# State space and convolution products moved from GpSimd to VectorE, ScalarE and TensorE; inputs fetched two chunks ahead; three projections' norms taken tile by tile

### Which function is being tuned?

```python
def rms_norm(x, g):                                   # ahead of the attention's projection
    y = xf * lax.rsqrt(jnp.mean(xf * xf, axis=-1, keepdims=True) + NORM_EPS)
    return (y * g).astype(x.dtype)
...
def long_conv(z, k_fft):                              # per feature, over the sequence
    Z = jnp.fft.rfft(z, n=2 * T, axis=1)
    return jnp.fft.irfft(Z * k_fft[None], n=2 * T, axis=1)[:, :T]
...
def _ssd_scan(x, dt, a_neg, bm, cm):                  # 32 heads of 64 in 4 groups, 8 chunks of 128 rows
    xf = (x * dt[..., None])
    decay = jnp.where(causal, jnp.exp(jnp.where(causal, seg, 0.0)), 0.0)
    cb = jnp.einsum('bclgn,bcsgn->bcgls', cc, bc)
    y_diag = jnp.einsum('bcghls,bcsghp->bclghp', cb[:, :, :, None] * decay, xf)
    states = jnp.einsum('bclgn,bclghp->bcghpn', bc, xf * decay_states[..., None])
    def step(h, inp):
        dec, st = inp
        return h * dec[..., None, None] + st, h
    _, prev = lax.scan(step, h0, ...)
    y_off = jnp.einsum('bclgn,bcghpn->bclghp', cc, prev) * jnp.exp(cs)[..., None]
    return y_diag + y_off
...
y = _ssd_scan(xs, dt, a_neg, bm, cm) + d_skip[:, None] * xs
y = y * jax.nn.silu(z)                                # then an rms norm over each group of 512
```

### Which lines change?

1. phase_conv: forward_pool is gone. VectorE makes the fourth product itself and waits for its own write before the next, and forms all six sums Y.
2. Turned: the root is taken per tile (Square, Sqrt, reciprocal, scale). In ScalarE's order hi of a tile stands behind the Square and Sqrt of the next one. The first weight block is issued after the fourth tile of x, ahead of the other four and of the constants; its halves are made after the fourth tile (in phase_ssd_in ScalarE and GpSimd make them first).
3. phase_ssd, transfers: xb in a ring of three, two chunks ahead; z in a ring of two, one ahead; the store of chunk c-1 follows the fetches.
4. phase_ssd, products: xf and xd are scaled by VectorE, a group of 512 columns at a time, three groups ahead, in single buffers; the state decays on VectorE. The skip term is no longer added: TensorE multiplies xb by diagonal blocks `skip` (made once by GpSimd) into the same bank as y, 4 products of 128 columns, and the 8 of y are 64 wide.
5. phase_ssd, order: the next chunk's blocks are transposed in groups of two, two and one at groups 0, 1 and 2, ahead of the step's products; the finished rows are scaled by ScalarE at group 1 (norm_a) and turned back at groups 2 and 3; std stands at group 3.

```diff
             e.dma_start(self.x[t % nx][:], self.src[t * 128:(t + 1) * 128, :]).then_inc(*self.x_in[t % nx].dma())
+            if t == 3:
+                between(e)
...
+    def stats(self, e, t):
+        st = self.st
+        e.wait_ge(*self.x_in[t].landed(1))
+        if t:
+            e.wait_ge(*self.x_sq.at(t))
+        e.activation(self.junk[:], self.x[t][:], ACT.Square, accum_out=st[:, 0, t:t + 1]).then_inc(*self.x_sq.inc())
+        e.wait_ge(*self.x_sq.now())
+        e.activation(st[:, 1, t:t + 1], st[:, 0, t:t + 1], ACT.Sqrt, bias=self.P.eps6, scale=1.0 / D).then_inc(*self.x_rms.inc())
...
     def scale(self, e, t):
         x, r = self.x[t][:], self.st[:, 2, t:t + 1]
+        e.wait_ge(*self.x_rms.at(t + 1))
+        e.reciprocal(r, self.st[:, 1, t:t + 1]).then_inc(*self.P.dve.inc())
+        e.wait_ge(*self.P.dve.now())
...
-    def scalar(self, e):
+    def scalar(self, e, between):
+        if not self.norm:
+            between(e)
+        for t in range(self.nt):
+            if self.norm:
+                self.stats(e, t)
+                if t == 3:
+                    between(e)
+                if t:
+                    self.hi(e, t - 1)
+            else:
+                self.hi(e, t)
         if self.norm:
-            self.stats(e)
-        for t in range(self.nt):
-            self.hi(e, t)
+            self.hi(e, self.nt - 1)
...
         e.tensor_tensor(pb, fa, kb, ALU.mult)
-        e.wait_ge(*f_g0.at(n + 1))
+        e.tensor_tensor(x[:], fb, kb, ALU.mult).then_inc(*dve.inc())
+        e.wait_ge(*dve.now())
         e.tensor_tensor(fb, fb, ka, ALU.mult).then_inc(*f_g3.inc())
...
+        e.tensor_tensor(Yv[:, 0], L[:, 0:4:2, :], L[:, 1:4:2, :], ALU.add)
+        e.tensor_tensor(Yv[:, 2], L[:, 0:4:2, :], L[:, 1:4:2, :], ALU.subtract)
         e.tensor_tensor(Yv[:, 1, 0], L[:, 4, :], L[:, 7, :], ALU.add)
         e.tensor_tensor(Yv[:, 3, 0], L[:, 4, :], L[:, 7, :], ALU.subtract)
         e.tensor_tensor(Yv[:, 1, 1], L[:, 6, :], L[:, 5, :], ALU.subtract)
         e.tensor_tensor(Yv[:, 3, 1], L[:, 6, :], L[:, 5, :], ALU.add).then_inc(*f_yv.inc())
-    def forward_pool(e, n):
...
     def sync(e):
-        tr.load(e)
-        for b in range(3):
+        tr.load(e, lambda e: W.load(e, 0))
+        for b in (1, 2):
             W.load(e, b)
...
-        tr.vector(e)
-        W.lo(e, 0)
+        tr.vector(e, lambda e: W.lo(e, 0))
...
+        tr.scalar(e, lambda e: W.hi(e, 0))
+        for b in range(1, 6):
...
     def sync(e):
-        tr.load(e)
+        tr.load(e, lambda e: W.load(e, 0))
         e.dma_start(cw[:], conv_w.rearrange("j (k p) -> p j k", p=128), allow_slow_non_contiguous=True
                     ).then_inc(*c_in.dma())
         e.dma_start(cb[:], col(conv_b), allow_slow_non_contiguous=True).then_inc(*c_in.dma())
-        W.loads(e)
+        for b in range(1, len(W.srcs)):
+            W.load(e, b)
...
-    xb, rr = P.ring("xb", 2, [128, 24, 128]), P.ring("rows", 2, [128, 32, 128])
-    zt, xs = P.sb("z", [128, 2048]), P.sb("xs", [128, 2048])
-    xf, xd, xk = (P.ring(n, 2, [128, 2048]) for n in ("xf", "xd", "xk"))
+    xb, rr = P.ring("xb", 3, [128, 24, 128]), P.ring("rows", 2, [128, 32, 128])
+    zt, xs = P.ring("z", 2, [128, 2048]), P.ring("xs", 2, [128, 2048])
+    xf, xd = P.sb("xf", [128, 2048]), P.sb("xd", [128, 2048])
+    skip = P.sb("skip", [128, 16, 128])
...
         fetch_x(e, 0)
+        fetch_x(e, 1)
         e.wait_ge(*c_tv.at(1))
         e.dma_start(csD.rearrange("(i p) l -> p i l", p=128), csT[:]).then_inc(*cs_out.dma())
         fetch_rows(e, 0)
+        fetch_z(e, 0)
         for c in range(8):
-            if c:
-                e.wait_ge(*y_gate.at(4 * c))
-            e.dma_start(zt[:], zD[c * 128:(c + 1) * 128, :]).then_inc(*z_in.dma())
             if c < 7:
-                fetch_x(e, c + 1)
                 fetch_rows(e, c + 1)
+                fetch_z(e, c + 1)
+            if c < 6:
+                fetch_x(e, c + 2)
             if c:
                 store(e, c - 1)
         store(e, 7)
     def fetch_x(e, c):
+        if c >= 3:
+            e.wait_ge(*y_mm.at(4 * (c - 2)))
+        e.dma_start(xb[c % 3][:], xbcD[:, c * 128:(c + 1) * 128].rearrange("(k p) t -> p k t", p=128)
+                    ).then_inc(*x_in[c % 3].dma())
+    def fetch_z(e, c):
         if c >= 2:
-            e.wait_ge(*y_mm.at(4 * (c - 1)))
-        e.dma_start(xb[c % 2][:], xbcD[:, c * 128:(c + 1) * 128].rearrange("(k p) t -> p k t", p=128)
-                    ).then_inc(*x_in[c % 2].dma())
+            e.wait_ge(*y_gate.at(4 * (c - 1)))
+        e.dma_start(zt[c % 2][:], zD[c * 128:(c + 1) * 128, :]).then_inc(*z_in[c % 2].dma())
...
         e.wait_ge(*w_v.at(n + 1))
         if n >= 2:
             e.wait_ge(*y_add.at(n - 1))
-        for h in range(8):
-            k = min(128, 512 - h * 64)
-            m = e.matmul(ps[:, 1 + n % 2, h * 64:h * 64 + k], dec[n % 3][:, h, :],
-                         xf[c % 2][:, g * 512 + h * 64:g * 512 + h * 64 + k], start=True, stop=True)
+        if n == 0:
+            e.wait_ge(*f_skip.at(1))
+        for b in range(4):
+            e.matmul(ps[:, 1 + n % 2, b * 128:b * 128 + 128], xb[c % 3][:, 4 * g + b, :], skip[:, 4 * g + b, :],
+                     start=True, stop=False)
+            for h in (2 * b, 2 * b + 1):
+                o, cols = ps[:, 1 + n % 2, h * 64:h * 64 + 64], slice(g * 512 + h * 64, g * 512 + h * 64 + 64)
+                m = e.matmul(o, dec[n % 3][:, h, :], xf[:, cols], start=False, stop=h % 2 == 1)
         m.then_inc(*y_mm.inc())
...
         for n in range(32):
             c, g = n // 4, n % 4
             if n + 1 < 32:
                 outer(e, n + 1)
+            if c < 7 and g < 3:
+                rows_mm(e, c + 1, turned_in[g])
             products(e, n)
-            if c and 0 < g < 3:
-                finish_mm(e, c - 1, g - 1)
-            if g == 0 and c < 7:
-                rows_mm(e, c + 1)
+            if c and g >= 2:
+                finish_mm(e, c - 1, g - 2)
         finish_mm(e, 7, 0)
         finish_mm(e, 7, 1)
...
-        e.tensor_tensor(o[:], o[:], xk[c % 2][:, g * 512:g * 512 + 512], ALU.add).then_inc(*off_2.inc())
+    def decay_v(e, n):
+        c, g = n // 4, n % 4
+        e.wait_ge(*off_mm.at(n + 1))
+        if n >= 4:
+            e.wait_ge(*st_add.at(n - 3))
+        e.tensor_tensor(v3(prev[:, g, :]), v3(prev[:, g, :]), bc(cdec[:, c, g * 8:g * 8 + 8], [128, 8, 64]), ALU.mult
+                        ).then_inc(*decay.inc())
...
             c, g = n // 4, n % 4
             off_v(e, n)
+            decay_v(e, n)
             if n + 1 < 32:
                 weights_v(e, n + 1)
             if n:
                 state_v(e, n - 1)
             gate_v(e, n)
+            if n + 3 < 32:
+                scale_rows(e, n + 3)
             if c and g == 0:
-                norm_v(e, c - 1)
-            elif c and g < 3:
-                finish_v(e, c - 1, g - 1)
-        state_v(e, 31)
-        norm_v(e, 7)
+                inverse_v(e, c - 1)
+            if c and g >= 2:
+                finish_v(e, c - 1, g - 2)
+        inverse_v(e, 7)
         finish_v(e, 7, 0)
...
+    def norm_a(e, c):
+        e.wait_ge(*inv_v.at(c + 1))
+        for g in range(4):
+            yg = yr[c % 2][:, g * 512:g * 512 + 512]
+            k = e.activation(yg, yg, ACT.Copy, scale=st[:, c, 8 + g:9 + g])
+        k.then_inc(*n_a.inc())
...
             if n + 2 < 32:
                 exponents_a(e, n + 2)
+            if c < 7 and g < 3:
+                rows_a(e, c + 1, turned_in[g])
+            if c and g == 1:
+                norm_a(e, c - 1)
             square_a(e, n)
-            if c and g == 0:
-                std(e, c - 1)
-            if g == 0 and c < 7:
-                rows_a(e, c + 1)
-        std(e, 7)
...
+    def scale_rows(e, m):
+        c, g = m // 4, m % 4
+        cols, hs = slice(g * 512, g * 512 + 512), slice(g * 8, g * 8 + 8)
+        e.wait_ge(*r_ev.at(5 * c + g + 1))
+        if c == 0 and g == 0:
+            e.wait_ge(*c_exp.at(3))
+        if c:
+            e.wait_ge(*y_mm.at(4 * (c - 1) + g + 1))
+        e.tensor_tensor(v3(xf[:, cols]), v3(xs[c % 2][:, cols]), bc(dt[:, c, hs], [128, 8, 64]), ALU.mult
+                        ).then_inc(*f_dt.inc())
+        if c:
+            e.wait_ge(*st_mm.at(4 * (c - 1) + g + 1))
+        e.wait_ge(*f_dt.at(4 * c + g + 1))
+        e.tensor_tensor(v3(xd[:, cols]), v3(xf[:, cols]), bc(dst[:, c, hs], [128, 8, 64]), ALU.mult
+                        ).then_inc(*f_dst.inc())
     def gpsimd(e):
-        e.wait_ge(*c_exp.at(3))
         e.wait_ge(*c_in.landed(6))
-        for i in range(3):
...
+        for half in range(2):
+            part = slice(64 * half, 64 * half + 64)
+            k = e.tensor_tensor(skip[part], P.ident[part].unsqueeze(1).to_broadcast([64, 16, 128]),
+                                bc(dsk[part, half::2], [64, 16, 128]), ALU.mult)
+        k.then_inc(*f_skip.inc())
...
```

(17 more changed lines are left out.)

136 lines of the change are left out of this document (39 added, 97 removed).

### Where does the old version spend its time?

One profiled execution on the slowest core, in us unless ns is written; L12 is line 12 of the kernel. 1 busy time (PEld: TensorE's weight loads), 2 busy tenths in 40 slices (PEclk: granted clock), 3 DMA queues, 4 the chain that ended last, 5 costly groups with the idle time before them and its releaser, 6 DMA issues. The chain is left out here.

```text
span 4576.3 us, 51343 instructions
## 1 busy us (share of the span) xinstructions
PE 3678.0 (80%) x19934; PEld 3187.0 (70%) x19934; DVE 2759.9 (60%) x3484; ACT 1953.0 (43%) x2904; POOL 865.9 (19%) x583
## 2 busy tenths in 40 slices
PE   7998676575999684997859995986885999766577
PEld 6787565465999583986659994775765988644466
DVE  6454598437888419886368885514743035567734
ACT  4222111414777304886137774515633222255522
POOL 2343122001111002000011111121203422244312
PEclk9999788787999796998879997988997999978889
DMA  4233322445999422002459996120034222243350
GB/s 144 96 115 103 142 74 66 150 164 202 399 399 388 129 68 59 10 13 80 158 202 390 393 397 201 51 69 12 29 126 129 93 88 92 68 153 111 119 202 37
DMA packets 318873, 677.50 MB, mean 148 GB/s; under 512 B 58343, under 2 KB 215271, under 8 KB 301224
## 3 DMA queue, kind: packets, MB, share of 16 engines
q1 hardware_dynamic: 289304, 565.41, 34.3%
q0 software_dynamic: 29328, 108.81, 7.1%
HBM read 551.59 MB, written 122.55 MB: 147 GB/s over the span
## 5 line engine op out<-in xcount | busy, mean ns | idle before, releaser
L1765 DVE TENSOR_TENSOR w_lo<-w_raw,w_hi 128x1536 fp32r<-128x1536 f32 (+1 forms) x344 | 646.1, 1904 | 102.5 <-ACT w_hi L1759 98.0
L1759 ACT ACTIVATE w_hi<-w_raw 128x1536 fp32r<-128x1536 f32 (+1 forms) x352 | 563.7, 1606 | 178.8 <-PE ps L188 174.5
L186 PE MATMUL ps<-uT_hi,w_hi 128*128 128x512 f32 (+1 forms) x1008 | 403.5, 400 | 31.8 <-DVE w_lo L433 13.2
L187 PE MATMUL ps<-uT_lo,w_hi 128*128 128x512 f32 (+1 forms) x1008 | 396.3, 393 | 0.0
L188 PE MATMUL ps<-uT_hi,w_lo 128*128 128x512 f32 (+1 forms) x1008 | 395.9, 393 | 0.0
L186 PE MATMUL ps<-w_hi,xT_hi 128*128 128x384 f32 x1024 | 347.2, 339 | 5.9 <-DVE xT_lo L1897 5.9
L188 PE MATMUL ps<-w_hi,xT_lo 128*128 128x384 f32 x1024 | 344.3, 336 | 0.0
L187 PE MATMUL ps<-w_lo,xT_hi 128*128 128x384 f32 x1024 | 344.0, 336 | 0.0
L186 PE MATMUL ps<-w_hi,y_hi 128*128 128x512 f32 x640 | 253.2, 396 | 79.3 <-DVE w_lo L373 79.3
L186 PE MATMUL ps<-w_hi,uT_hi 128*128 128x256 f32 x960 | 271.4, 283 | 22.6 <-POOL w_lo L373 15.8
L187 PE MATMUL ps<-w_lo,uT_hi 128*128 128x256 f32 x960 | 271.2, 282 | 0.0
(11 more groups left out here) (484 smaller groups left out, 9093.5 us busy)
## 6 DMA issues: line engine op xcount, KB each, us to landing
w_raw<-in_exp_w_gate SPq DMA_DIRECT2D x128, 768.0 KB, 10.6
w_raw<-in_exp_w_up SPq DMA_DIRECT2D x128, 768.0 KB, 8.3
w_raw<-in_exp_w_down SPq DMA_DIRECT2D x96, 1024.0 KB, 7.8
w_raw<-in_ssd_w_in SPq DMA_DIRECT2D x21, 1024.0 KB, 5.4
rows<-csD SPq DMA_DIRECT2D x8, 2048.0 KB, 14.3
KD<-kst POOLq DMA_DIRECT2D x12, 1024.0 KB, 4.2
K<-KD SPq DMA_DIRECT2D x12, 1024.0 KB, 4.8
y_raw<-yD SPq DMA_DIRECT2D x24, 512.0 KB, 8.5
```

Source lines behind the costliest of these rows:

```text
L186: e.matmul(out, a.hi, b.hi, start=start, stop=False)
L187: e.matmul(out, a.hi, b.lo, start=False, stop=False)
L1759: e.activation(wsp[n % NSPLIT].hi[:, 0:w], raw[n % NRAW][:, 0:w], ACT.Copy).then_inc(*w_hi.inc())
L1765: e.tensor_tensor(o.lo[:, 0:w], raw[n % NRAW][:, 0:w], o.hi[:, 0:w].bitcast(F32), ALU.subtract).then_inc(*done.inc())
```

### How fast was the old version?

| | us |
|---|---|
| median of three runs | 4564.16 (4560.53 to 4564.67) |
| the profiled execution | 4578.06, its span 4576.3, granted clock 0.898 |
| phase_conv | 493 to 803 |
| phase_qkv_in, to its last instruction | 1520 to 1705 |
| phase_ab_in | 2799 to 3054 |
| phase_ssd_in | 3481 to 3983 |
| phase_ssd, to the landing of its last store | 3986 to 4357 |

### What was expected?

Bound: VectorE in the convolution, TensorE in the projections, nobody throughout in the state space phase, where engines wait for xb. Terms −21 + 3.4 − 5 − 7 − 87 = −116.6 gave 4447.5 against 4564.16; range 4424 to 4495.

### What happened to the run time?

Faster: a run takes 2.6% less time than it did.

The changed kernel takes 4450.3 us in the median of 4 runs (4440.4 to 4455.1), against 4562.3 of the kernel before in the same series (4555.6 to 4564.7): a ratio of 0.9743, 95% interval 0.9729 to 0.9756. The prediction said 4447, which is 0.9743 of the 4564.2 it started from.

What follows compares the result with a forecast made beforehand.

Steps and rivals of the forecast that it cites:

- the state space phase: Whole phase: 284 us against 371.3, −87, from start 39, loop 205, waits 22 and end 18.
- ssd_in: State space projection: weight sent before conv_b, so the first main matmul comes earlier; −7 us, range −3 to −9.5.
- Convolution: 12 steps: VectorE no longer stretched by GpSimd but makes its product too; −21 us, weak end −15, strong end −23.
- qkv_in: Attention projection: root by tile, round trip 4.9 us, first main matmul later; +3.4 us, between +2 and +5.
- ab_in: Projection with root by tile: −5.8 us, part lost to GpSimd's low half; −5 taken, range −2 to −7.
- State space, the step: VectorE's step 7.4 us in the two groups with finishing, 6.2 in the others; TensorE 5.8 at full clock.
- the waits and the end: State space phase: 22 us for all waits, between 5 and 55; 18 us for the end.
- rival A: State space phase: clock stays as it was, steps of some 8.4 us, phase −54; 4480 in all; chance 0.14.
- C: State space phase: TensorE at its lower level throughout, 11.6 us a step plus 0.7, phase +67; 4602; chance 0.03.
- B: State space waits 5 us instead of 22, clock full, other terms at their strong ends; 4423; chance 0.09.
- D: State space rows arrive late, ten us a chunk, and convolution is bound by TensorE; 4539; chance 0.02.

Runs made afterwards that it cites:

- the version above: Changed kernel with transposes behind products, yT doubled, later skip products, one attention-projection root, ScalarE's last copies and ssd_in's weight split reordered: 4413.8 us, ratio 0.9662.

### Why was the prediction right, point by point?

In the profiles the five phases sum to −119.2 against −116.6. The causes that the prediction named are the ones that the runs show, but that the sum came so near is in part luck: the state space phase fell 8.5 short, and ssd_in gave 7.9 more than was put, most of it for a reason that was not in the sum. What the state space phase owes to the ring of z, to the scaling by ScalarE and to the skip term on TensorE, each alone, was not tried.

**Convolution.** −21.9 against −21 (−19.6 against the old convolution's other profile, 306.4). Each row of the step is as worked out, and the run with idle work shows the cause: the same VectorE queue, put beside GpSimd's reads, pays 49 us. The convolution stayed bound by VectorE (245 of 287).

**qkv_in.** The mechanism is as put, the size 0.8 off at the main matmul (+2.6) and 1.3 at the phase's end, within what this phase varies by. VectorE's evictions in qkv_in, then TensorE's transposes in ab_in:

```profile
1510.65 1.29 DVE L293 TENSOR_TENSOR v<-ps,g 128x512 f32<-128x512 f32 x2 [9.07 <-DMA g<-in_mix_norm_g]
...
1515.29 1.28 DVE L293 TENSOR_TENSOR v<-ps,g 128x512 f32<-128x512 f32 x2
...
1519.93 1.28 DVE L293 TENSOR_TENSOR v<-ps,g 128x512 f32<-128x512 f32 x2
...
2799.35 1.97 PE L280 MATMUL ps<-ident,x 128*128 128x128 f32 x8 [3.45 <-DVE x L262]
2807.20 1.97 PE L280 MATMUL ps<-ident,x 128*128 128x128 f32 x8 [5.88 <-DVE x L262]
```

g lands by 1510.65, 17.5 us into the phase (the prediction's 1537 is 17.2); the round trip is 4.64, not 4.9: the estimate for the small operations was too high. One of the five rounds takes 5.39, for the weight's low half (2.28 on VectorE) did not wholly fall into a gap.

**ab_in.** −4.9 at the main matmul against −5. The round trip is 5.18, and one of them 7.85 (2799.35 to 2807.20), the 2.7 us of GpSimd's low half; the prediction had 0 to 3.5 for it.

**ssd_in.** The main matmul comes 6.1 earlier against −7, and VectorE's first low half takes 4.75 beside GpSimd's as said. But the phase is 14.9 shorter. That an edit moves the first main matmul and nothing else, as the prediction put it, did not hold here. The low half, then TensorE's busy time and records in 80 us of main matmuls, before and after:

```profile
3463.10 4.75 DVE L305 TENSOR_TENSOR uT_lo<-v,uT_hi 128x1024 fp32r<-128x1024 f32 x1 [6.52 <-ACT uT_hi L300]
...
3520.00:3600.00 80.00, 80.00 (x681) 80.00 (x681) 0.00 (x0) 16.52 (x32) 28.95 (x32) 1.00 0.30 99
...
3488.00:3568.00 80.00, 80.00 (x708) 80.00 (x707) 0.00 (x0) 18.75 (x34) 32.53 (x37) 1.00 0.32 106
```

At the full clock the same 1536 instructions go at 117.5 ns before and 113.0 after, which is 6.8 us. Another 1.9 us come from the first 19 of them: before, TensorE had stood idle for 15.83 us ahead of them, the clock was granted at 0.5 for the next 4 us, and they went at 213 ns; after, TensorE is busy with transposes up to the first, and the clock is full from there.

**State space, the step.** 6.1 and 7.32 us against 6.2 and 7.4. TensorE's y product, the last of four pieces of 2 + 4 records and the next instruction:

```profile
4082.90 0.44 PE L3157 MATMUL ps<-skip,xb 128*128 128x128 f32 x2
4083.17 0.56 PE L3161 MATMUL ps<-xf,dec 128*128 128x64 f32 x4
4083.57 0.44 PE L3126 MATMUL ps<-xb 128*128 128x128 f32 x2
```

Four 64-column records take 0.40 (4083.17 to 4083.57), 0.10 each, next to 0.118 assumed; half of it, the other bound, is excluded. The 0.14 that the prediction read is the length of such a row over four, and a row's length counts the last record to its end (0.56 here too, 4083.17). Four skip products more in each step left the phase's time as it was, so TensorE had the room that the prediction gave it. The clock rose to 0.85, against rival A.

**State space, what was mis-sized: the waits and the end.** The phase came out 8.5 above the 284. Start: 40.1 against 39. GpSimd's skip products lock the softplus as put; after them in the fence, VectorE's first operation in the phase's first and in its last step:

```profile
3946.27 7.45 POOL L3385 TENSOR_TENSOR skip<-ident,dsk 64x2048 f32<-64x2048 f32 x2 [9.74 <-DMA tri<-in_c_tri]
...
3948.84 1.35 DVE L2387 TENSOR_SCALAR sp<-sp 128x256 f32<-128x256 f32 x1 [2.27 <-ACT sp L2381]
...
3952.02 1.98 DVE L2391 TENSOR_TENSOR sp<-sp 128x256 f32<-128x256 f32 x1
...
3978.94 0.69 DVE L3216 TENSOR_TENSOR yo<-ps,ecs 128x512 f32<-128x512 f32 x1
...
4211.59 0.68 DVE L3216 TENSOR_TENSOR yo<-ps,ecs 128x512 f32<-128x512 f32 x1
```

1.35 and 1.98 instead of 0.29 and 0.42 are 2.6 (2.4 in the prediction); a TENSOR_SCALAR is held up as well. Loop: 232.7 from the first to the last off (3978.94 to 4211.59) against 227. VectorE's own work in it was sized right: 205 in the prediction, and 205.0 in the version above in which no such wait is left. So the waits were 27.7 instead of 22. Those at a chunk's start are 3.0 to 3.2, with one of 3.43, rather than 2.5; their place, TensorE's own queue, was right, but it is the next chunk's transposes that stand ahead, held by VectorE's last evictions, rather than those of the finished rows themselves. End: 19.8 against 18. The wait of 4.98 for the store of chunk 6 was not foreseen; it costs 1.2, for in the runs where the store lands in time the same eviction waits 3.8 for TensorE, and the end takes 18.6.

**The rivals.** A (4480) and C did not come: the granted clock rose, to 0.85 here, to 0.89 with more work on TensorE and to 0.91 with fewer waits. B's time (4423) was passed only by the last version (4413.8), in which TensorE's transposes and ScalarE's copies were moved and the waits went. D: the rows were never late; one wait of 5.5 us for them stands at the start alone. The Trainium skill's rule on the shared port ("SBUF — State Buffer", "Who interferes with whom") agrees with the run with idle work on GpSimd: operations with two SBUF inputs take 1234 to 1497 ns in the mean instead of 682 to 692, the one with a PSUM input stays at 684.

### What carries over to other kernels?

Work given to a second engine is not free when both read the same memory (here 49 and 76 us for work that nobody reads): before splitting elementwise work between VectorE and GpSimd, look for twins in VectorE's rows of which one is three times the other. A wait that tops the list of waits can cover others: here 54 us of waiting were removed and 19 won, and only with the rest of the change 79. After such a change read the first step of each repeat, since the next wait is in the order of a queue, here two lines on TensorE and two on ScalarE worth 28 us.
